# Residual kept by tokens, with 512-column products into it and norms by row

**Profile.** One profiled execution on the slowest core, in us unless ns is written; L12 is line 12 of the kernel. 1 busy time (PEld: TensorE's weight loads), 2 busy tenths in 40 slices (PEclk: granted clock), 3 DMA queues, 4 the chain that ended last, 5 costly groups with the idle time before them and its releaser, 6 DMA issues.

```text
span 1001.6 us, 16032 instructions
## 1 busy us (share of the span) xinstructions
PE 964.0 (96%) x6491; PEld 875.2 (87%) x6495; DVE 801.5 (80%) x1094; ACT 528.3 (53%) x655; POOL 22.8 (2%) x19
## 2 busy tenths in 40 slices
PE   6999969999999999999999999999999999999998
PEld 6999848899999999989999988988889998888886
DVE  6897984798888888799989878888975758765555
ACT  4887264554444556545444446556566464445452
POOL 1000000200000000000000000000000110000000
PEclk9999989999999999999999999999999999999999
DMA  8853321577776757479898865544433558755551
GB/s 246 250 167 126 122 84 48 174 254 272 230 264 227 270 193 252 127 261 336 290 374 284 299 223 126 185 153 126 127 127 119 169 176 281 242 190 191 186 168 42
DMA packets 146779, 199.86 MB, mean 200 GB/s; under 512 B 13232, under 2 KB 123818, under 8 KB 146730
## 3 DMA queue, kind: packets, MB, share of 16 engines
q1 hardware_dynamic: 146730, 199.20, 59.4%
HBM read 198.13 MB, written 1.05 MB: 199 GB/s over the span
## 4 chain that ended last, share of the span: by engine, by line
PE 68%; DVE 19%; ACT 4%; issue 4%; SPq 2%; DMA 1%; POOL 0%; DVEq 0%; ACTq 0%
PE psX L1819 21%; PE psX L1784 12%; DVE wlo L970 4%; PE psA L1784 4%; PE psA L1780 4%; PE psA L1779 4%; PE psX L1789 2%; PE psX L1791 2%; PE psX L1790 2%; PE psA L1796 2%; PE psA L1797 2%; PE psA L1798 2%; ACT whi L487 2%; PE psX L1847 2%; PE psX L1857 2%
## 5 line engine op out<-in xcount | busy, mean ns | idle before, releaser
L970 DVE TENSOR_TENSOR wlo<-raw,whi 128x2048 fp32r<-128x2048 f32 x151 | 345.5, 2289 | 74.6 <-ACT whi L487 74.2
L487 ACT CAST whi<-raw 128x2048 fp32r<-128x2048 f32 x150 | 286.1, 1911 | 112.1 <-PE psA L1784 64.4
L1819 PE MATMUL psX<-hboth,whi 128*128 128x512 f32 x960 | 229.1, 391 | 0.6 <-DVE scr L1376 0.6
L1819 PEld LDWEIGHTS psX<-hboth,whi 128*128 128x128 f32 x960 | 177.1, 188 | 35.6 <-DVE scr L1376 0.8
L1784 PEld LDWEIGHTS psX<-hboth,wlo 128*128 128x128 f32 x1200 | 153.0, 191 | 4.7
L1784 PE MATMUL psX<-hboth,wlo 128*128 128x256 f32 x1200 | 155.7, 283 | 0.0
L732 ACT COPY scr<-psX 128x512 f32<-128x512 f32 x60 | 35.2, 586 | 147.5 <-PE psX L1784 147.5
L1779 PE MATMUL psA<-oh,whi 128*128 128x256 f32 x320 | 77.7, 283 | 0.0
L1780 PE MATMUL psA<-ol,whi 128*128 128x256 f32 x320 | 77.7, 283 | 0.0
L1779 PEld LDWEIGHTS psA<-oh,whi 128*128 128x128 f32 x320 | 61.4, 192 | 0.0
L1780 PEld LDWEIGHTS psA<-ol,whi 128*128 128x128 f32 x320 | 61.4, 192 | 0.0
(11 more groups left out here) (378 smaller groups left out, 1745.5 us busy)
## 6 DMA issues: line engine op xcount, KB each, us to landing
raw<-in_ffn_w SPq DMA_DIRECT2D x66, 1024.0 KB, 5.4
scr<-in_ada_w SPq DMA_DIRECT2D x36, 1024.0 KB, 7.6
raw<-in_w_in SPq DMA_DIRECT2D x33, 1024.0 KB, 5.7
raw<-in_w_ffn_gate SPq DMA_DIRECT2D x11, 1024.0 KB, 5.4
raw<-in_w_ffn_up SPq DMA_DIRECT2D x11, 1024.0 KB, 5.4
raw<-in_w_ffn_down SPq DMA_DIRECT2D x11, 1024.0 KB, 4.9
raw<-in_w_out SPq DMA_DIRECT2D x8, 1024.0 KB, 5.1
raw<-in_w_ple_gate SPq DMA_DIRECT2D x4, 1024.0 KB, 5.2
```

The source lines that it names most:

```text
L487: a_.copy(whi[b % 3][:, :], raw[b % 3][:, :]).then_inc(sem("hi_ready"), 1)
L970: v_.tensor_tensor(wlo[b % 3][:, :], raw[b % 3][:, :], whi[b % 3][:, :].bitcast(F32), ALU.subtract).then_inc(sem("lo_ready"), 1)
L1819: pe.matmul(psX[:, 2 * n + t, :], kview(whi[b % 3], KT)[:, k, P * t:P * t + P], hboth[:, k, :, :].rearrange("p x s -> p (x s)"), start=(k ...
```

**Starting point.**

- time, median of 3 runs: 1002.81 us (1002.65 to 1003.28)
- profiled execution: 1003.38 us, its span 1001.6 us
- TensorE busy: 964.0 us (96%)
- VectorE busy: 801.5 us (80%)
- ScalarE busy: 528.3 us (53%)
- GpSimd busy: 22.8 us (2%)
- chain that ended last: 68% TensorE, 19% VectorE, 4% ScalarE
- nine steps of the first feed-forward (201.13 to 353.20): TensorE 152.07, VectorE 135.21 us
- nine steps of the second (434.30 to 586.00): TensorE 151.70, VectorE 140.47 us
- from there to 612.00, with the norm that follows: TensorE 23.00 of 26.00 us
- DMA: 199.86 MB, 200 GB/s

**Computes.**

```python
# first block
h = rmsnorm(x, norm_mix_g)
x = x + concat(diff_attention(h), hgrn2(h)) @ w_out
x = x + conv_glu(rmsnorm(x, norm_ffn_g), ...)          # 2816 hidden features
gate = sigmoid(rmsnorm(x, norm_ple_g) @ w_ple_gate)
x = x + (p @ w_ple) * gate
x = rmsnorm(x, final_norm_g)
# second block; mod = silu(c) @ ada_w + ada_b, in 9 vectors of 1024
h = rms_norm(x, g0) * (1 + scale0) + shift0
x = x + 0.5 * gate0 * swiglu(h, ...)                   # 2816 hidden features
h = rms_norm(x, g1) * (1 + scale1) + shift1
x = x + gate1 * (hybrid_mixer(h) @ w_out_2)
h = rms_norm(x, g2) * (1 + scale2) + shift2
x = x + 0.5 * gate2 * swiglu(h, ...)                   # 2816 hidden features
```

**Patch.** The residual is kept as `xr`, with tokens on partitions (two tiles of 128) and features along the free axis. All products into it (the two output projections, the per-layer gate and embedding, the down products) have activations stationary and 512 columns of weights moving. The sum of squares is taken along the row by ScalarE, in halves of 512. The root of a token scales a 128 x 128 diagonal tile, and a float32 product of a piece of `xr` with that tile turns and scales it at once (`row_turn`); the second norm turns without scaling, and the root is applied in the sigmoid. Gains and shifts then come in by ScalarE and VectorE, read from PSUM. The gates of the second block, which were scalars of a partition, are written to DRAM and read back to all partitions by GpSimd's DMA queue. The zero fills, the products for means, the turns of x and the product that spread the last gate are gone.

```diff
@@ gpsimd @@
-            for m in PAIRED:
-                for k in range(0, 6, 2):
-                    pool.wait_ge(sem("sq_ready"), KT * (m - 1) + k + 2)
-                    nc.gpsimd.tensor_tensor(nb[:, k, :], nb[:, k, :], nb[:, k + 1, :], ALU.add).then_inc(sem("sq_pair"), 1)
+            for n, (at, ready) in enumerate(((16, (sem("gate_set"), 1)), (40, (sem("mod_set"), 3)), (64, (sem("gate_set"), 2)))):
+                pool.wait_ge(*ready)
+                pool.dma_start(gate_dram[n].rearrange("(k p) -> p k", p=P), modT[:, at:at + KT], allow_slow_non_contiguous=True).then_inc(sem("gate_kept"), 16)
+                pool.wait_ge(sem("gate_kept"), 16 * n + 16)
+                if n:
+                    pool.wait_ge(sem("x_ready"), (X_FFN2, X_OUT2)[n - 1] + 4)
+                pool.dma_start(grow[:, :], gate_dram[n].partition_broadcast(P)).then_inc(sem("gate_row"), 16)
@@ scalar @@
+            def row_square(m, t, c):
+
+                act.wait_ge(sem("x_ready"), X_ROWS[m] + 2 * t + c + 1)
...
+                a_.activation(ada_t[:, side(c)] if m == 3 else nbr[:, t, side(c)], xr[:, t, side(c)], ACT.Square,
+                              accum_out=st(sq_at + 2 * t + c)).then_inc(sem("row_square"), 1)
+                if c == 0:
+                    act.wait_ge(sem("row_square"), 4 * (m - 1) + 2 * t + 1)
+                    a_.activation(st(rb_at + t), st(sq_at + 2 * t), ACT.Identity, bias=eps, scale=1.0 / D).then_inc(sem("row_bias"), 1)
+
+            def row_root(m, t):
+
+                act.wait_ge(sem("row_square"), 4 * (m - 1) + 2 * t + 2)
+                act.wait_ge(sem("row_bias"), 2 * (m - 1) + t + 1)
+                a_.activation(st(rl_at + t), st(sq_at + 2 * t + 1), ACT.Ln, bias=st(rb_at + t), scale=1.0 / D).then_inc(sem("row_log"), 1)
+                act.wait_ge(sem("row_log"), 2 * (m - 1) + t + 1)
+                a_.activation(st(rs_at + t), st(rl_at + t), ACT.Exp, scale=-0.5).then_inc(sem("row_root"), 1)
...
+            def row_hi(m, gain, shift):
+
+                for k in range(KT):
+                    act.wait_ge(sem("h_turned"), 4 * (m - 1) + k // 2 + 1)
+                    a_.activation(hh[:, k, :], h_of[m][:, k, :], ACT.Identity, bias=shift(k), scale=gain(k)).then_inc(sem("hhi_ready"), 1)
...
@@ vector @@
+            def x_update(x_at, n, bank, ready, gate=None):
+
+                t, c = HALVES[n]
+                dve.wait_ge(*ready)
+                x, y = xr[:, t, side(c)], nbr[:, t, side(c)]
+                if gate is None:
+                    v_.tensor_tensor(x, x, bank, ALU.add).then_inc(sem("x_ready"), 1)
+                    return
+                dve.wait_ge(sem("gate_row"), 16 * gate)
+                link(v_.tensor_tensor(y, bank, grow[:, side(c)], ALU.mult))
+                v_.tensor_tensor(x, x, y, ALU.add).then_inc(sem("x_ready"), 1)
+
+            def row_scale(m, t):
+
+                dve.wait_ge(*((sem("gain_root"), t + 1) if m == 3 else (sem("row_root"), 2 * (m - 1) + t + 1)))
+                v_.tensor_scalar(diag[:, t, :], ident, st((gr_at if m == 3 else rs_at) + t), None, ALU.mult).then_inc(sem("diag_set"), 1)
...
@@ tensor @@
-            def mean(m, j):
...
-                ins = pe.matmul(psS[:, 0:S], ones1k[:, :], nb[:, k, :], start=(j == 0), stop=(j == 4),
-                                skip_group_check=True)
...
+            def row_turn(m, t):
+
+                if m != 2:
+                    pe.wait_ge(sem("diag_set"), 2 * (m - 1 - (m > 2)) + t + 1)
+                for k in range(KT):
+                    src = (nbr if m == 3 else xr)[:, t, P * k:P * k + P]
...
+                        ins = pe.transpose(h_of[m][:, k, tile_of(t)], src, ident)
+                    else:
+                        ins = pe.matmul(h_of[m][:, k, tile_of(t)], src, diag[:, t, :], start=(t == 0 and k % 2 == 0), stop=True, skip_group_check=True)
+                    if t and k % 2:
+                        ins.then_inc(sem("h_turned"), 1)
...
+            def down_high(b, g, q, first):
+
+                t, c = HALVES[g]
+                for k in range(2):
+                    w = kview(whi[b % 3], 2)[:, k, side(c)]
+                    pe.matmul(psA[:, g, :], oh[:, q + k, tile_of(t)], w, start=(first and k == 0), stop=False, skip_group_check=True)
+                    pe.matmul(psA[:, g, :], ol[:, q + k, tile_of(t)], w, start=False, stop=False, skip_group_check=True)
+
+            def down_low(b, g, q, stop):
+
+                t, c = HALVES[g]
+                for k in range(2):
+                    ins = pe.matmul(psA[:, g, :], oh[:, q + k, tile_of(t)], kview(wlo[b % 3], 2)[:, k, side(c)], start=False,
+                                    stop=(stop and k == 1), skip_group_check=True)
+                return ins
...
-                for o in range(KT):
-                    for k in range(2):
-                        high2(acc(o), b, 2, lambda w: w[:, k, P * o:P * o + P], oh[:, k, :], ol[:, k, :], False)
-                have(b, i)
-                for o in range(KT):
-                    for k in range(2):
-                        ins = low1(acc(o), b, 2, lambda w: w[:, k, P * o:P * o + P], oh[:, k, :], False)
...
```

More of the change, by code:

```diff
@@ L209, in two_blocks, with sums, in2_bank, side @@
         GATE, UP = 0, 1
[L210 to L216, removed]
+        accx = psX[:, :, :].rearrange("p a (b c) -> p (a b) c", b=2)
+        nbr = nb[:, :, :].rearrange("p k s -> p (k s)").rearrange("p (t d) -> p t d", t=TT)
+        h_of = {1: accv, 2: accx, 3: accv, 4: accx, 5: accx}
+        FIRST = [(psX, 2, 3), (psX, 2, 3), (psA, 0, 1)]
+        def sums(f):
+            return (FSTEP - 1) * f
+        def in2_bank(j):
+            return psA[:, j, :] if j < 2 else psX[:, j % 3, :]
+        def side(c):
+            return slice(512 * c, 512 * c + 512)
+        def tile_of(t):
+            return slice(P * t, P * t + P)
         def cst(name, n=None):
@@ L428, in _ @@
             for j in range(4):
-                load(PGATE + j, cols(PGATE + j, A["w_ple_gate"][0], 256 * j))
+                load(PGATE + j, square(PGATE + j, A["w_ple_gate"][0], j // 2, j % 2))
                 if j == 0:
@@ L447, in _ @@
             for j in range(4):
-                load(OUT2 + j, cols(OUT2 + j, A["w_out_2"][0], 256 * j))
+                load(OUT2 + j, square(OUT2 + j, A["w_out_2"][0], j // 2, j % 2))
             ffn(FFN3, 2, *(A[f"ffn2_{w}_2"][0] for w in ("w1", "w3", "w2")))
             o_v = out[0].rearrange("(t p) d -> p t d", p=P)
-            for g in range(4):
-                t, half = g // 2, slice(512 * (g % 2), 512 * (g % 2) + 512)
+            for g, (t, c) in enumerate(HALVES):
                 sp.wait_ge(sem("out_ready"), g + 1)
-                sp.dma_start(o_v[:, t, half], xrow[:, t, half]).then_inc(sem("stored"), 16)
+                sp.dma_start(o_v[:, t, side(c)], xr[:, t, side(c)]).then_inc(sem("stored"), 16)
             sp.wait_ge(sem("stored"), 64)
@@ L487, in hi @@
                 a_.copy(whi[b % 3][:, :], raw[b % 3][:, :]).then_inc(sem("hi_ready"), 1)
[L489 to L520, removed]
@@ L696, in _, with ffn @@
             norm_hi("da", 0)
[L697 to L708, removed]
+            hi(OUT1 + 3)
+            hi(OUT1 + 4)
+            row_square(1, 0, 0)
+            row_square(1, 0, 1)
+            row_root(1, 0)
+            row_square(1, 1, 0)
+            hi(OUT1 + 5)
+            row_square(1, 1, 1)
+            row_root(1, 1)
+            row_hi(1, lambda k: colA("norm_ffn", k), lambda k: zero)
+            def ffn(b, f):
+                fn = ACT.Gelu if f == 0 else ACT.Silu
                 def first_gate():
@@ L794, in _ @@
-            norm(3, need_pairs(X_PGATE), lambda k: modT[:, k:k + 1], None, 6)
+            a_.preload_act_table_set("natural_log_exp_and_others")
+            for t in range(TT):
+                for c in range(2):
+                    row_square(2, t, c)
+                row_root(2, t)
+                if t == 0:
+                    hi(PLE + 1)
+            row_hi(2, lambda k: colA("norm_ple", k), lambda k: zero)
+            hi(PLE + 2)
+            hi(PGATE + 2)
+            hi(PGATE + 3)
+            hi(PGATE + 4)
@@ new lines, in _, with gate_sig @@
+            act.wait_ge(sem("row_root"), 4)
+            def gate_sig(n):
+                t, c = HALVES[n]
+                act.wait_ge(*((sem("pg_rows"), n + 1) if n < 2 else (sem("wt_used"), PGATE + n + 1)))
+                if n >= 2:
+                    act.wait_ge(sem("x_ready"), X_PGATE + n - 1)
+                a_.activation(f_s[:, n % 2, :], psX[:, 2 * c + t, :], ACT.Sigmoid, scale=st(rs_at + t)).then_inc(sem("pg_sig"), 1)
+            for n in range(3):
+                gate_sig(n)
+                if n:
+                    row_square(3, 0, n - 1)
+                    gain_square(0, n - 1)
@@ L795, in _ @@
+            hi(PGATE + 5)
+            gate_sig(3)
+            a_.preload_act_table_set("natural_log_exp_and_others")
+            row_square(3, 1, 0)
+            gain_square(1, 0)
```

(244 more changed lines are left out.)

454 lines of the change are left out of this document (138 added, 316 removed).

**Effect.** New time over old: 1.015, so slower.

The changed kernel took 1018.01 us (median of 4, 1017.63 to 1019.30), against 1003.04 us before (median of 4): 1.015 times (95% interval 1.0133 to 1.0168), slower by 15 us.

What follows compares the result with a forecast made beforehand. TensorE, busy in 96% of the span, was taken to bound the kernel. Wide products -11, fills and turns -4, norms +2 and the end +2 us summed to -11 us: 992 us, range 984 to 1000.

Steps and rivals of the forecast that it cites:

- A pair of narrow products made one wide one is worth 13 ns, 840 pairs 11 us.: Down products, output projections, per-layer gate and embedding: two 256-column products made one 512-column product save 13 ns, 11 us in all.
- the 0.32 us a step that was forecast: Feed-forward steps: 24 wide products for 24 narrow pairs bring a step from 16.90 to 16.58 us.
- the 312 pairs outside the feed-forwards: Pairs in the two output projections, the per-layer gate and its embedding, counted at 13 ns each.
- At the end the gate's two DMA trips add 2 us.: Kernel end: gate ready at 988.5 us, arrives near 995 after two trips, then four updates and the store: +2 us.
- VectorE still fits in a step of 16.58 us.: Feed-forward loops: VectorE, at 140 of 152 us in the second loop, still fits in the shorter step.
- The five norms cost +2 us together.: All five norms: diagonal turns, about 4 us of TensorE each, come in, mean products go, serial chain equally long: +2 us.
- Zero fills and turns saved, -4 us.: Whole kernel: the zero fills and turns that the change removes save 4 us.
- The adverse case: Strongest way to slower: 3 us more at each of five norms, 5 us more at the end, about 1012 us; slower 0.09.

**Why the prediction was wrong.**

The prediction was 992 us, faster; it came out at 1018 us, slower by 15. The main cause: the gates of the second block now make a trip over DRAM, a scattered write of 4 KB and a read of 512 KB, on the DMA engines that carry the weights. With the last gate spread by a product again, the end came 7.7 us earlier (29.0 instead of 36.7 us from the last gate products); with the other two left out as well, a stall in the second feed-forward was gone (4.4 us in the trace of the change, 6.5 us in that with the last gate alone undone), and the kernel took 1.0026 times the time of before instead of 1.015, each compared on its own chip. That is some 12 of the 15 us, and 7.7 and 4.4 sum to the same. The second cause is the new tile of row statistics, 128 bytes a partition, which pushed the tiles allocated behind it: put behind all others, it gave back 5.8 us (1008.36 to 1002.52). Without both, the change is faster than the kernel before by 0.31% (0.9969, interval 0.9955 to 0.9983). Those last two runs leave out the first two gates, so a version that still computes them by another way would pay for that.

- **"A pair of narrow products made one wide one is worth 13 ns, 840 pairs 11 us."** The mechanism was right and the size held only where the tiles lay as before. With the statistics moved away the first feed-forward's nine steps took 149.2 us instead of 152.0, which is the 0.32 us a step that was forecast; the 312 pairs outside the feed-forwards were not measured by themselves. As the change stood the nine steps took 151.5: all 512-column products, those that the change did not touch included, were 232 ns apart instead of 227. The prediction took the price of a wide product from the third feed-forward of before, at another placement; 5 ns on each of some 2,100 wide products would be 10 us; 5.8 us were measured, and the 256-column products, about 1 ns closer together, gave a part back. The kernel before also slows with 128 unused bytes there (1.0028 times; a wide product lasts 395 ns instead of 390), which shows that the placement does it.
- **"At the end the gate's two DMA trips add 2 us."** This is the step that failed. The read of 512 KB was sized rightly (4.2 us forecast, 4.3 us measured at the end); the write of 4 KB was given the remaining 2.3 us of the 6.5 that were forecast from gate to arrival, and it took 8.6 us there (8.6 to 13.4 over the three gates). The gate arrived after 13.8 us, and the end came 8.5 us later than before, not 2. The Trainium skill, DMA: Bandwidth & Descriptors, section Rules for kernel authors, says that a non-contiguous last dimension becomes one descriptor per element, and its Specifications that below 512 bytes a transfer is read, modified and written. The write's 9.4 us for 4 KB fits both, and no run here tells them apart; the trace shows each write as 16 packets of 256 bytes, not as elements.
- **What was not thought of: the same trip amid the weight stream.** The first gate's write fell into the second feed-forward, whose DMA share is 0.9. From 442 to 451 us, up to its landing, the weights moved at 110 GB/s (334 without the trips, 380 in the stretch behind), a load of modulation weights took 15.6 us to land, VectorE waited 6.4 us and TensorE 2.7 us. TensorE then started again at its lower clock, with its products 0.43 us apart instead of 0.23.
- **"VectorE still fits in a step of 16.58 us."** Right: with the trips gone and the row statistics behind all other tiles the steps took 16.57 us.
- **"The five norms cost +2 us together."** Too little, and the reason given, that the new chain of small steps is as long as the old one, failed for the third norm. The way from the first feed-forward to the second, with the second and third norm, came out 2.1 to 2.8 us longer in every run of the change, and that from the second to the third, with the fourth and fifth norm, 2.6 to 3.4 us longer, with or without trips (but for the run with the fold moved). In the third norm TensorE waits 6.2 us for the diagonal, where the first products behind three norms of the kernel before together waited 2.9 us for ScalarE: the squares, the gains' squares and the small ScalarE operations on one value a token follow each other. Ahead of the fourth it waits 4.3 us for VectorE before the small products that fold the modulation; moving these behind the first down groups made that stage 3 us longer. The turns themselves were estimated well: 1.9 to 6.0 us a norm, 4 were forecast.
- **"Zero fills and turns saved, -4 us."** Open. The way to the first feed-forward was 4.3 us shorter in the one trace of the change, but in the traces from one other chip only 0.2 to 2.2 us shorter than in that of the kernel before with its 128 unused bytes, which ran there too.
- **The adverse case named the right place with the wrong weight.** It put 5 us more on the gate's trips at the end, with the 2 us of the sum 7, which is near the 8.5 us measured, and 3 us on each of five norms, 15 together, where the two stretches with four of them came out some 5 us longer. It had neither the trip amid the weights nor the placement; slower got a chance of 0.09.

Two things stay open. One is what makes the write slow: it is scattered, it goes to DRAM and it is issued by GpSimd. No run sent the gate as one contiguous row or from another queue, so that the 4-byte pieces are the reason is argued, not shown. A store to DRAM from SyncE's queue, 256 KB of the result in runs of 2,048 bytes, lands in 2.0 us, and the 512 KB read on GpSimd's queue in 4.3, so neither DRAM nor that queue alone has to cost 8.6. The other is which of the shifted tiles slows the wide products, and why 128 bytes do so. The Trainium skill, SBUF — State Buffer, section Specifications (TRN2), names lines of 16 bytes, of which 128 bytes are a whole number, so that by these lines alone a contiguous operand would not feel the shift; the measured 390 and 395 ns say that something else counts, and the measurement decides.

**What to carry to other kernels.**

Before a small vector is sent over DRAM to be spread, look for a measured price of just such a write, and at what else is on the DMA engines: 4 KB scattered in pieces of 4 bytes took longer than 512 KB and held up the weights of another queue; a product with a diagonal tile did the same in 6.1 us, copies and waits included. When a tile is added, put small ones behind the large ones, or compare the distance of unchanged products in both traces: if it moved, the placement is part of what is measured. A price taken from another stage of the same kernel holds for that placement alone.

**What the runs showed of the hardware.**

The distance of back-to-back 512-column products was 227 or 232 ns depending on 128 bytes of shift of some tiles, in the traces of all eight kernels, while that of 256-column ones went from 120 to 119 ns.

A short wait of TensorE can cost more than itself. Behind the wait of 2.7 us in the second feed-forward, the chain of waits of the changed kernel shows:

```profile
457.66 0.43 PE psA L2138
458.08 0.43 PE psA L2139
...
460.22 0.43 PE psA L2138
460.64 0.36 PE psA L2139
461.00 0.23 PE psA L2138
```

The products are 0.43 us apart, then 0.23: the granted clock was at the lower of its levels (1.2 GHz) and came back to 2.4. The window from 452 to 462 us has a mean granted clock of 0.83. Ten products, from 456.88 to 461.00 us, took 4.1 us where ten at 0.23 us take 2.3: 1.8 us on top of the 2.7. The Trainium skill, TensorE: Matmul & The Clock Gate, section Part 1, says that the array is clocked at 1.2 GHz when idle; this trace agrees: the lower clock begins at 457.4 us, behind the 2.7 us in which TensorE stood.
